# Attention stage of a hybrid layer: narrower TensorE tiles, and the RWKV feature work placed inside attention

## The edit

- Row sums: each product makes 32 output rows, and four go to four column groups of one bank; four copies instead of 16.
- Rotary scores: two heads share a 128-row tile and use its halves; no zero padding. Retention scores likewise. The loop takes two heads of one query tile at a time.
- Low-rank products: 32-row tiles of one packed weight tile. Those of the first direction, the key norms and their reciprocals stand ahead of attention, those of the other behind retention.
- Shifts of v and r and the first scan stand between attention's groups on VectorE.
- Retention's gate is projected with features on partitions; gain and bias are applied at the transposed copy, which stands in the first RWKV batch.
- Query weights load one projection group earlier; the first norm's weights load later; many buffers move.

```diff
-            for q in range(16):
-                if q >= 2:
-                    pe.wait_ge(sem("rows_out"), q - 1)
-                nc.tensor.matmul(bank[q % 2][:, :], ones, acc.rearrange("p a b -> p (a b)")[:, BANK * q:BANK * (q + 1)],
-                                 start=True, stop=True).then_inc(sem("rows"), 1)
+            for i in range(4):
+                for j in range(4):
+                    q = 4 * i + j
+                    last = nc.tensor.matmul(bank[4 + i][32 * j:32 * j + 32, :], ones[:, 0:32],
+                                            acc.rearrange("p a b -> p (a b)")[:, BANK * q:BANK * (q + 1)],
+                                            start=True, stop=True, skip_group_check=True)
+                last.then_inc(sem("rows"), 1)
...
 # TensorE, ahead of attention: 8 low-rank products, values, key norms
+                part = slice(32 * (2 * a + d), 32 * (2 * a + d) + 32)
+                nc.tensor.matmul(bank[n % 4 if d else 4 + n % 4][:, :], lwt[part, c * P:(c + 1) * P], wad[part],
+                                 start=True, stop=True).then_inc(sem("lora"), 1)
...
+            pe.wait_ge(sem("kk_root"), TT)
+            for g in range(B_HEADS + 2):
...
+                    for o in range(2):
+                        nc.tensor.matmul(score[o][:, :], qn[:, 2 * p + o, q], kn[:, 2 * p + o, :], start=True,
+                                         stop=True, skip_group_check=True)
+                    for half in range(2):
+                        cc = slice(half * 256, half * 256 + 256)
+                        for o in range(2):
+                            last = nc.tensor.matmul(score[o][:, cc], qrr[PAR[o], p, q], kr[PAR[o], cc], start=False,
+                                                    stop=True, skip_group_check=True)
-                    nc.tensor.matmul(score_bank[u % 3][:, :], qn[:, h, q], kn[:, h, :], start=True, stop=False)
-                    nc.tensor.matmul(score_bank[u % 3][:, :], qrz[:, h, q], kr, start=False, stop=True).then_inc(
-                        sem("scores"), 1)
...
 # VectorE: key norms ahead of attention, shifts inside it
+            for tt in range(TT):
+                normalise(tt)
+            for g in range(B_HEADS):
+                dve.wait_ge(sem("scores"), g + 1)
+                for o in range(2):
+                    u = 2 * g + o
+                    V(nc.vector.tensor_reduce(mx[:, u:u + 1], bank[SCORE[2 * (g % 2) + o]][:, :], AX.X, ALU.max))
...
+                for o in range(2):
+                    u = 2 * g + o
+                    dve.wait_ge(sem("exps"), u + 1)
...
+                if g < 4:
+                    shift(tiles4(vs, g), vp[:, g], 8 + g, signal="v_shift")
+                    if g == 3:
+                        dve.wait_ge(sem("lora_out"), 8)
+                        cumulate(0)
+                else:
+                    c = g - 4
+                    shift(tiles4(rs, c), split(rp[:, c, :], 1, LAT + 2), c)
...
 # retention scores
+                    last = nc.tensor.matmul(bank[RET_S[n]][:, (kt % 2) * LAT:(kt % 2 + 1) * LAT],
+                                            rk[PAR[o], p, kt * P:(kt + 1) * P], rq[PAR[o], p, :], start=True,
+                                            stop=True, skip_group_check=True)
-                                                    rk[:, h // 2, kt * P:(kt + 1) * P], rqz[:, h, :], start=True,
-                                                    stop=True, skip_group_check=True)
...
+            sp.wait_ge(sem("proj"), last_tile[len(groups) - 2] + 1)
+            sp.dma_start(wuq, t["mla_w_uq"][0].rearrange("(k p) n -> p k n", p=P)).then_inc(sem("uq_in"), 16)
             sp.wait_ge(sem("proj"), len(tiles))
-            sp.dma_start(wuq, t["mla_w_uq"][0].rearrange("(k p) n -> p k n", p=P)).then_inc(sem("uq_in"), 16)
```

More of the change, by code:

```diff
@@ L207, in build_program @@
         macc = cols(o0 + 8192, 2, (8 - PE_BANKS) * BANK)
-        wring = [cols(wr0 + 4096 * s, KT, 256) for s in range(3)]
+        wring = [cols(wr0 + 4096 * ((s + 1) % 3), KT, 256) for s in range(3)]
         gring = [cols(gr0 + 1024 * s, 1024) for s in range(4)]
@@ L242, in build_program @@
                     tiles.append((g, True, j, w, both, rk[:, (c - COL_RK) // P, :]))
[L243 to L248, removed]
+                elif c >= COL_GT:
+                    tiles.append((g, True, j, w, lat, gt[:, (c - COL_GT) // P, :]))
+            if COL_RV <= c0 < COL_GT:
+                for tt in range(TT):
+                    tiles.append((g, False, 0, 256, (tt * P, tt * P + P), rv[:, tt, c0 - COL_RV:c0 - COL_RV + 256]))
         last_tile = {g: n for n, (g, *_) in enumerate(tiles)}
@@ L264, in build_program @@
         vB = cols(wr0, TT, B_HEADS * B_VD)
-        prob = [cols(wr0 + 4096 + BANK * s, TOK) for s in range(3)]
-        probT = [cols(wr0 + 4096 + BANK * (3 + s), TT, P) for s in range(2)]
-        score_bank = [bank[0], bank[1], bank[6]]
+        prob = [cols(wr0 + 4096 + BANK * s, TOK) for s in range(4)]
+        probT = [cols(wr0 + 4096 + BANK * (4 + s), TT, P) for s in range(4)]
+        SCORE = (0, 1, 6, 7)
         mx, den, rden = small[:, 0:16], small[:, 16:32], small[:, 32:48]
[L271 to L275, removed]
+        dTall = cols(x0 + 4096, C_HEADS * TT, LAT)
+        att = [cols(x0 + 1024 * h, TT, LAT) for h in range(C_HEADS)]
+        nt, oC = cols(wr0, LT, C_W), cols(wr0 + 1024, LT, C_W)
+        ntT = split(cols(wr0, LT * C_W), 4, LAT)
         rtmp2 = cols(gr0 + 2304, BANK)
-        gnc = cols(wr0 + 8192, 2, C_W)
         oCT = cols(o0, 4, LAT)
@@ L280, in build_program @@
         stat = small[:, 48:304]
[L283 to L301, removed]
+        sigw = [cols(gr0, TT, 4, P), cols(x0, TT, 4, P)]
+        siga = [cols(gr0 + 2048, TT, 4, P), cols(x0 + 2048, TT, 4, P)]
+        vtok = cols(x0 + 4096, TT, 2, 4, CH)
+        gup = cols(x0 + 6144, A_W)
+        yacc = cols(x0 + 6656, LT, 2, 4, CH)
+        lwt = cols(o0 + 13824, A_W)
+        wadt = cols(o0 + 14336, 2, 256)
+        gsig = cols(o0 + 14912, LAT)
         acc0 = N_CONST + N_VEC + KT * 2 + 32 * 2 + 536
@@ L475, in _ @@
                     sem(f"x_in{tt}"), 16)
+            for i, name in enumerate(("rw_w_up", "rw_w_up", "rw_a_up", "rw_a_up")):
+                sp.dma_start(lwt[32 * i:32 * i + 32, :], t[name][0, i % 2]).then_inc(sem("lora_in"), 16)
             mw = t["mod_w"][0]
@@ L691, in _ @@
             pool.wait_ge(*step("rw_prep0"))
+            pool.wait_ge(sem("ret_s"), 2 * C_HEADS)
             keys(0)
-            pool.wait_ge(*step("rw_prep"))
+            pool.wait_ge(*step("shifted"))
+            for v in [state] + zs[0:4]:
+                nc.gpsimd.memset(v, 0.0)
+            pool.wait_ge(sem("lora"), 16)
+            nc.gpsimd.memset(zs[4], 0.0).then_inc(step("rw_zero")[0], 1)
+            pool.wait_ge(sem("ret_o"), C_HEADS)
             pool.wait_ge(*step("folded"))
@@ L732, in _ @@
             rows(V_GNB, t["rw_gn_b"][0].rearrange("(r p) -> r p", p=P), 4)
+            rows(V_RGG, t["ret_gn_g"][0].rearrange("(r p) -> r p", p=P), 4)
+            rows(V_RGB, t["ret_gn_b"][0].rearrange("(r p) -> r p", p=P), 4)
             act.wait_ge(sem("c_in"), 32)
@@ L755, in _ @@
                 nc.scalar.activation(dst, src, ACT.Copy).then_inc(sem("proj_out"), 1)
-            for q in range(16):
+            for q in range(4):
                 act.wait_ge(sem("rows"), q + 1)
-                nc.scalar.activation(acc.rearrange("p a b -> p (a b)")[:, BANK * q:BANK * (q + 1)], bank[q % 2][:, :],
+                nc.scalar.activation(acc[:, 0, BANK * q:BANK * (q + 1)], bank[4 + q][:, :],
                                      ACT.Copy).then_inc(sem("rows_out"), 1)
@@ L776, in _ @@
+            for n in range(8):
+                lora(n)
             for n in range(2 * TT):
                 act.wait_ge(sem("v_mm"), n + 1)
-                nc.scalar.activation(vB[:, n // 2, BANK * (n % 2):BANK * (n % 2 + 1)], bank[4 + n % 4][:, :],
+                nc.scalar.activation(vB[:, n // 2, BANK * (n % 2):BANK * (n % 2 + 1)], bank[n % 4][:, :],
                                      ACT.Copy).then_inc(sem("v_out"), 1)
[L780 to L808, removed]
-                i, c = LORAS[n // 4], n % 4
-                act.wait_ge(sem("lora"), n + 1)
-                bias = (V_W0 if i < 2 else V_A0) + 4 * (i % 2) + c
-                dst = (sigw if i < 2 else siga)[i % 2][:, :, c, :]
-                nc.scalar.activation(dst, split(bank[n % 4][:, :], 4, P), ACT.Sigmoid,
-                                     bias=vec[:, bias:bias + 1]).then_inc(sem("lora_out"), 1)
+            for tt in range(TT):
+                act.wait_ge(sem("kk_sum"), tt + 1)
+                nc.scalar.activation(sqa[:, tt, :], bank[4 + tt][:, :], ACT.Sqrt, bias=eps[:, 2:3]).then_inc(
+                    sem("kk_root"), 1)
@@ new lines, in turned_out @@
+            def turned_out(g, o):
+                n = 2 * g + o
+                act.wait_ge(sem("prob_t"), n + 1)
+                if g >= 2:
```

(205 more changed lines are left out.)

265 lines of the change are left out of this document (97 added, 168 removed).

## What the kernel has to compute

```python
# modulation rows: c @ mod_w + mod_b (summed over 128 partitions)
# attention, 8 heads, 256 queries, 512 keys:
q = rms_norm(cq) @ w_uq         # 128 plain + 64 rotary columns per head
k, v = rms_norm(ckv) @ w_ukv    # k gets one shared 64-column rotary part
o = softmax((q_nope @ k_nope.T + q_rope @ kr.T) * scale) @ v
# retention, 4 heads of 64 key columns:
o = ((q @ k.T) * decay) @ v;  o = layer_norm(o) * silu(gt)
# RWKV features, before a scan over time:
pa = pa + (centred_shift(pa) - pa) * mu
w = exp(-c * sigmoid(w0 + tanh(wd) @ w_up)); a = sigmoid(a0 + ad @ a_up)   # rank 32, two directions
kk = k * k_k;  kk = kk * rsqrt(sum(kk * kk) + eps)
```

## Baseline

| what | value |
|---|---|
| time, median of 3 | 1678.79 us |
| profiled execution | 1674.74 us, span 1673.1 us |
| TensorE busy | 1551.8 us, 93% |
| VectorE busy | 617.6 us, 37% |
| ScalarE busy | 263.5 us, 16% |
| GpSimd busy | 128.7 us, 8% |
| chain that ended last | PE 85%, DVE 9%, DMA 3% |

### Its profile

One profiled execution on the slowest core, in us unless ns is written; L12 is line 12 of the kernel. 1 busy time (PEld: TensorE's weight loads), 2 busy tenths in 40 slices (PEclk: granted clock), 3 DMA queues, 4 the chain that ended last, 5 costly groups with the idle time before them and its releaser, 6 DMA issues.

```text
span 1673.1 us, 47430 instructions
## 1 busy us (share of the span) xinstructions
PE 1551.8 (93%) x21620; PEld 1192.8 (71%) x21620; DVE 617.6 (37%) x947; ACT 263.5 (16%) x538; POOL 128.7 (8%) x189
## 2 busy tenths in 40 slices
PE   6889999999999996999999997699999999999986
PEld 3156446557855573899996443388999999999972
DVE  4745666652035659565653307400000000001005
ACT  2020000000032437112211003111001000000123
POOL 0002222220000014021200000000000000000000
PEclk9979999999999998799989998799999999999998
DMA  9989999994130000000004742259999999999931
GB/s 364 427 311 369 326 342 338 343 371 149 48 127 32 19 24 1 3 4 4 4 28 153 302 137 102 99 225 358 393 385 397 400 399 384 399 401 381 401 146 50
DMA packets 96220, 382.50 MB, mean 229 GB/s; under 512 B 12955, under 2 KB 45970, under 8 KB 67058
## 3 DMA queue, kind: packets, MB, share of 16 engines
q1 hardware_dynamic: 77524, 313.78, 48.1%
q0 software_dynamic: 18432, 67.12, 10.9%
q10 hardware_dynamic: 160, 0.05, 0.0%
HBM read 378.78 MB, written 2.13 MB: 228 GB/s over the span
## 4 chain that ended last, share of the span: by engine, by line
PE 85%; DVE 9%; DMA 3%; issue 2%; ACT 1%; SPq 0%; DVEq 0%; ACTq 0%
PE bank L2056 20%; PE bank L1584 16%; PE bank L1777 11%; PE bank L2087 10%; PE bank L1937 6%; PE bank L1587 5%; DMA arena<-in_mod_w_dram 2%; PE bank L1553 2%; PE bank L2032 2%; PE bank L1784 1%; PE bank L1700 1%; PE bank L1597 1%; PE bank L1638 1%; PE bank L2111 1%; PE bank L1649 1%
## 5 line engine op out<-in xcount | busy, mean ns | idle before, releaser
L2056 PE MATMUL bank<-arena 128*64 128x96 f32 x8192 | 345.9, 245 | 4.3 <-DVE arena L1495 2.1
L2056 PEld LDWEIGHTS bank<-arena 128*64 128x64 f32 x8192 | 343.6, 136 | 5.0 <-issue 5.0
L1584 PE MATMUL bank<-arena 128*128 128x512 f32 (+2 forms) x800 | 270.3, 500 | 1.3 <-ACT arena L745 1.3
L1584 PEld LDWEIGHTS bank<-arena 128*128 128x128 f32 (+1 forms) x800 | 151.3, 189 | 119.7 <-issue 108.9
L1777 PE MATMUL bank<-arena 64*64 64x32 f32 (+2 forms) x5952 | 209.0, 233 | 22.5 <-DVE arena L1241 10.4
L1777 PEld LDWEIGHTS bank<-arena 64*64 64x64 f32 x5952 | 203.9, 147 | 30.9 <-issue 12.1
L1048 DVE SCALAR_TENSOR_TENSOR arena<-arena 128x1024 f32<-128x1024 f32 x128 | 163.7, 1285 | 104.2 <-DMA arena<-in_mod_w_dram 103.7
L1501 DVE TENSOR_TENSOR arena<-arena,bank 128x192 f32<-128x192 f32 x32 | 11.3, 354 | 461.4 <-ACT arena L979 461.4
L2087 PE MATMUL bank<-arena 128*64 128x96 f32 x4096 | 173.2, 246 | 2.0 <-issue 2.0
L2087 PEld LDWEIGHTS bank<-arena 128*64 128x64 f32 x4096 | 171.1, 137 | 2.4 <-issue 2.4
L1937 PE MATMUL bank<-arena 128*128 128x512 f32 x256 | 111.9, 595 | 0.0
(11 more groups left out here) (316 smaller groups left out, 1158.2 us busy)
## 6 DMA issues: line engine op xcount, KB each, us to landing
arena<-in_exp_w_dram SPq DMA_DIRECT2D x192, 1024.0 KB, 6.7
arena<-in_mod_w_dram POOLq DMA_DIRECT2D x128, 512.0 KB, 6.4
arena<-in_mod_w_dram SPq DMA_DIRECT2D x16, 2048.0 KB, 10.2
arena<-in_w_in_dram SPq DMA_DIRECT2D x15, 2048.0 KB, 17.5
arena<-in_w_out_dram SPq DMA_DIRECT2D x12, 768.0 KB, 6.3
arena<-parked_rows SPq DMA_DIRECT2D x1, 4096.0 KB, 15.7
arena<-in_w_out_dram SPq DMA_DIRECT2D x4, 1024.0 KB, 4.8
arena<-in_mla_w_uq_dram SPq DMA_DIRECT2D x1, 3072.0 KB, 11.7
```

The source lines that it names most:

```text
L1584: last = nc.tensor.matmul(bank[n % 8][0:w, 0:t1 - t0], wring[g % 3][:, k, j:j + w], xT[:, k, t0:t1], start=(k == 0), stop=(k == KT - 1))
L2056: last = nc.tensor.matmul(bank[2 * (f // 2) + w][q, (f % 2) * WIN:(f % 2 + 1) * WIN], ering[(2 * (k // 4) + w) % 6][:, k % 4, f * P:(f + 1 ...
```

## Measured

Run time stayed within half a per cent, down by 0.49%.

The kernel after takes 1668.41 us (median of 8, 1662.8 to 1674.48) against 1678.66 us (median of 8, 1675.24 to 1685.53): ratio 0.9951, 95% interval 0.9933 to 0.9969. It is 10 us faster, where 27 us were forecast, and lies above the stated range. In a later set of runs the same kernel took 1665.91 against 1675.15 us (ratio 0.9938, 0.9915 to 0.9961).

What follows compares the result with a forecast made beforehand. A TensorE-VectorE chain between input projection and RWKV loop was taken as the bound. The first RWKV product 28 us earlier (12 from row sums and query weights), less about 1 us in the loop, gave 1652 us, range 1640 to 1664.

Steps and rivals of the forecast that it cites:

- the rest, on which the forecast had put 16 us: Everything but row sums and earlier query weights: the 16 us forecast for the work moved off the chain behind attention.
- Row sums as four column tiles side by side, 12 us: Ahead of the query products: row sums fall from 15.1 to about 4 us; with earlier query weights, 12 us saved.
- First row maximum 6 us later, near 563: Start of attention: low-rank products, values, key norms and reciprocals put ahead delay the first row maximum about 6 us.
- 9 us of low-rank products: Ahead of attention: eight low-rank products and sigmoids, half of 16.1 us and 7.8 us idle, some 9 with the tanh.
- 49 us of attention: Attention: about 6 us a pair, 49 us as before; TensorE needs less, VectorE carries maxima, scalings and a shift.
- The rival of a lower clock through attention: Attention: VectorE's shifts cost several us per pair and idle TensorE gets the lower clock; 1690 us, slower, chance 0.03.
- 23 us from the end of attention to the first RWKV product (563 and 49 make 612; 635): Behind attention: retention, eight low-rank products (6 us) and value transposes remain; first RWKV product near 635.
- The 3 us saved in retention: Retention behind attention: 64-row tiles save 3 us.
- The starting point, 663.66: Start of the first RWKV product in the kernel before, from which the forecast counted 28 us earlier, near 635.
- 1 us given back in the loop: Inside the RWKV loop: retention's turn and the wait for its norm give back about 1 us.
- Nothing further on: Behind the first RWKV product: beyond about 1 us given back inside the loop, the prediction named no further loss.

## Afterwards

### Why the prediction was wrong: the moved work stayed on the chain, and the loop's end lost clock

The kernel became 10 us faster (1678.66 to 1668.41 us), not 27. **The main cause: of the whole change only the row sums, with the earlier load of the query weights, shorten the kernel; the rest, on which the forecast had put 16 us, nets nothing.** Put alone into the kernel before, the row sums and that load gave 12 us (1662.03 against 1674.26 us). With part of the 3.5 MB of loads at the end of the RWKV loop put later in both, the kernel with row sums alone takes 1658.15 us and the kernel with the whole change 1659.25 us. What the rest moved out of the chain behind attention came back on it ahead of attention, and of the 4 to 8 us by which it still led at the first RWKV product (642.77 against 646.67 and 651.18 us in two traces with the row sums alone) 0.3 us were left at the end.

- *Row sums as four column tiles side by side, 12 us.* Right. They took 3.68 instead of 15.10 us, and the query products began at 482.86 instead of 495.32. The Trainium skill ("TensorE: Matmul & The Clock Gate", section "Why this matters for your kernels") has small column tiles run together and gives 2.38 times for three; this trace agrees that they run together, with 4.1 times for four (15.10 over 3.68).
- *First row maximum 6 us later, near 563.* Mis-sized: 569.17. The 563 is 6 us behind 557.34, which is the first normalised probability; the first row maximum of before stood at 555.31, so it came 14 us later. The order of the work ahead of attention was foreseen, its sizes were not. The key products ended near 523.8, and from there 9 us of low-rank products, the 14.2 us that the values took in before and 16 us of VectorE lead to the 563 of the forecast. Measured: 10.2 us until the values began (the 9 was low already, as half of the 16.1 and half of the 7.8 us named for it make 12), 15.95 us of values, 2.7 us for the last copy, a table load and the first root, which had no term, and 16.4 us of reciprocals and multiplies. TensorE had waited 2.68 us for a table load and the tanh (1.28 and 0.63 us), and its granted clock then was 0.50 from 528 to 536 us; in the kernel with the norms first the values ran at 1.00 and took 13.79 us. VectorE stood idle for 20.7 us up to the first root, and TensorE for 11.2 us up to the first probability. The order of norms and values decides: with the norms ahead of the values, the row maximum came at 558.48 and the kernel took 10.5 us less (1648.75 against 1659.25 us, both with the loads put later).
- *49 us of attention.* Slightly better: eight pairs from 569.17 to 614.9, 5.7 us each, held by VectorE's maxima, scalings and shift and by ScalarE's two exponentials. It made up for half of the late start. The rival of a lower clock through attention held for its first us only: 0.50 to 0.56 from 568 to 576 us, 1.00 behind.
- *23 us from the end of attention to the first RWKV product (563 and 49 make 612; 635).* Mis-sized by 5: 28 us. The 3 us saved in retention are right (3.77 and 7.36 us in place of 14.29). But TensorE still had 0.66 us of transposes and 3.57 us of attention's values to finish ahead of the retention scores, for which the 23 us have no room beside retention, the low-rank products with their table load (1.28, 0.70 and 4.18 us) and the value transposes (5.48 us).
- *The starting point, 663.66.* It was partly chance. In that trace the last probability took 3.64 us on VectorE instead of 0.50; in the kernel before with the loads put later it took 0.59 and the first RWKV product came at 658.11. The long one came in two of the four traces of these stages. In all four GpSimd was zeroing buffers beside it (598.6 to 603.1 us in before), which the change does away with there; whether that is the cause was not tried. Against the kernel before with the loads put later the whole change gained 15 us there, of which 12.6 us were there at the first query product already (495.43 against 482.86).
- *1 us given back in the loop.* Mis-sized: retention's transposes (1.90 us) and the end of its norm (1.24 and 0.21 us) stand in the chain of the first batches, and 3.6 us were given back.
- *Nothing further on.* This was the step not thought of. At the loop's end 3.5 MB of loads run and TensorE stops; in after it stopped twice (1.04 and 2.01 us) and then had the clock of 1.2 GHz for some 25 us in one trace and 10 us in another. With 2.75 MB of the loads put later the stops fell to 0.6 us, the clock stayed at 1.00, and the kernel took 1659.25 us, 6.7 us less than the 1665.91 of the unchanged one; before gained 4 us by the same edit (1669.95 against 1674.26).

Behind the experts, too, all four traces of the whole change, with other edits or none, show a second stop before the last transposes (2.28, 2.00, 2.55 and 2.00 us), and the four of the kernel before and its variants don't: these have one stop of 4.0 to 4.6 us, which the traces of the whole change have too. Why was not tried; it is most of the last 2.4 us.

The stops carry no waited-for name. That they wait for instructions is an inference: during the burst the instruction queue moved only three transfers of about 16 KB in 20 us. With 2.75 MB of the loads put later it moved five in 25 us, which is no clear difference, so how the burst stops TensorE stays open. The Trainium skill ("Runtime: NRT & Kernel Launch", section "Instruction fetch mechanics") says that a sequencer fetches 16 KiB blocks over a DMA queue of its own, mostly hidden. The trace agrees on the size (87 packets, 1.43 MB); if this is what stops TensorE, it was not hidden here.

### What to carry to other kernels

Work moved to another place in a chain is saved only if something else runs beside it there: look for what the moving engine will wait for in the new place, and put its inputs ahead of independent work. Try the parts of a large change alone: here one small part held all of the net gain. After moving the middle of a kernel, look at the granted clock of the stages behind it, and keep bulk loads away from stretches of many tiny matmuls.

### What the runs showed of the hardware that was not expected

- A stop of TensorE of 2 us while loads fill the DMA engines (share 0.97 to 1.02) was followed by 8 to 25 us of reduced clock; a stop of 0.6 us, with most of the loads put later, was not.
- The 32-row low-rank products gained little where they stand: eight of them, in two row groups by turns, held TensorE for 2.61 and 4.35 us, most of it at a granted clock of 0.50, against 6.88 us at 1.00 for eight of 128 rows in before. What the narrow tiles are worth at one clock is not shown; four column tiles were worth 4.1 times at 1.00.
- The whole kernel's time moves with the mean granted clock from run to run: of the ten repeats of after the quickest (1660.64 us) had 0.956 and the slowest (1674.39 us) 0.947.
